# Reciprocal roots, residual updates, norms and transposes released per token tile

## What was changed

GpSimd computes each reciprocal root for one token tile at a time, as soon as the statistics of that tile are there, with one signal for each tile. VectorE waits for the root of tile t ahead of the residual update and the norm of tile t. TensorE's transposes run tile by tile: for each tile it waits for that tile's xn and writes its 128 columns into all four banks, and it signals a bank as filled with the second tile.

```diff
--- before.py
+++ after.py
@@ -726,9 +726,17 @@
                 signal_filled(mm, name)
 
             def transpose_h(w):
-                for j in range(4):
-                    pe.wait_ge(xn_ready, NT * (w + 1))
-                    transposes(("ht", w, j), [xn[:, t, c * P:(c + 1) * P] for c in (2 * j, 2 * j + 1) for t in range(NT)])
+                for t in range(NT):
+                    pe.wait_ge(xn_ready, NT * w + t + 1)
+                    for j in range(4):
+                        name = ("ht", w, j)
+                        if t == 0:
+                            wait_free(pe, name)
+                        for i in range(2):
+                            c = 2 * j + i
+                            mm = pe.transpose(bank(name)[:, i * TOK + t * P:i * TOK + (t + 1) * P], xn[:, t, c * P:(c + 1) * P], ident)
+                        if t == NT - 1:
+                            signal_filled(mm, name)
 
             def h_tile(k, t):
                 return hT[:, k, t * P:(t + 1) * P]
@@ -1360,19 +1368,26 @@
 
             link(pool.memset(half_neg[:, :], -0.5))
 
+            def inverse_root(out, squares, signal):
+
+                link(pool.tensor_scalar(out, squares, 1.0 / D, EPS, ALU.mult, ALU.add))
+                tell(pool.tensor_tensor(out, out, half_neg[:, 0:1], ALU.pow), signal)
+
             def x_rstd(w):
-                pool.wait_ge(ss_ready, NT * (w + 1))
-                link(pool.tensor_scalar(rstd[:, w, :], ss[:, w, :], 1.0 / D, EPS, ALU.mult, ALU.add))
-                tell(pool.tensor_tensor(rstd[:, w, :], rstd[:, w, :], half_neg[:, 0:NT], ALU.pow), rstd_ready)
+                for t in range(NT):
+                    pool.wait_ge(ss_ready, NT * w + t + 1)
+                    inverse_root(rstd[:, w, t:t + 1], ss[:, w, t:t + 1], rstd_ready)
 
             def y_rstd(w):
-                pool.wait_ge(ssy_ready, 4 * w + (2 if w == 3 else 4))
-                if w < 3:
-                    link(pool.tensor_tensor(rstdy[:, w, :], ssy[:, w, :, 0], ssy[:, w, :, 1], ALU.add))
-                    link(pool.tensor_scalar(rstdy[:, w, :], rstdy[:, w, :], 1.0 / D, EPS, ALU.mult, ALU.add))
-                else:
-                    link(pool.tensor_scalar(rstdy[:, w, :], ssy[:, w, :, 0], 1.0 / D, EPS, ALU.mult, ALU.add))
-                tell(pool.tensor_tensor(rstdy[:, w, :], rstdy[:, w, :], half_neg[:, 0:NT], ALU.pow), rstdy_ready)
+                for t in range(NT):
+                    if w < 3:
+                        pool.wait_ge(ssy_ready, 4 * w + 2 * t + 2)
+                        link(pool.tensor_tensor(rstdy[:, w, t:t + 1], ssy[:, w, t, 0:1], ssy[:, w, t, 1:2], ALU.add))
+                        squares = rstdy[:, w, t:t + 1]
+                    else:
+                        pool.wait_ge(ssy_ready, 4 * w + t + 1)
+                        squares = ssy[:, w, t, 0:1]
+                    inverse_root(rstdy[:, w, t:t + 1], squares, rstdy_ready)
 
             def head_rstd(g, t):
                 pool.wait_ge(fo_arg, NT * g + t + 1)
@@ -1558,8 +1573,8 @@
                 tt(out, value, hi.bitcast(F32), ALU.subtract).then_inc(lhs_lo, 1)
 
             def norm_x(w):
-                dve.wait_ge(rstd_ready, w + 1)
                 for t in range(NT):
+                    dve.wait_ge(rstd_ready, NT * w + t + 1)
                     tell(ts(xn[:, t, :], x[:, t, :], rstd[:, w, t:t + 1], None, ALU.mult), xn_ready)
 
             def modulate(w):
@@ -1588,8 +1603,8 @@
                             hand_over(tt(xn[:, t, cols], bank(name)[:, :], A[:, w % A_RING, cols], ALU.mult), name)
                         else:
                             link(tt(xn[:, t, cols], yout[:, t, cols], A[:, w % A_RING, cols], ALU.mult))
-                dve.wait_ge(rstdy_ready, w + 1)
                 for t in range(NT):
+                    dve.wait_ge(rstdy_ready, NT * w + t + 1)
                     tell(stt(out=x[:, t, :], in0=xn[:, t, :], scalar=rstdy[:, w, t:t + 1], in1=x[:, t, :], op0=ALU.mult, op1=ALU.add), x_ready)
```

## What the kernel has to compute

```python
def _rmsnorm(x, g):
    xf = x.astype(jnp.float32)
    y = xf * lax.rsqrt(jnp.mean(xf * xf, axis=-1, keepdims=True) + EPS) * g
    return y.astype(x.dtype)
...
    for layer in range(DEPTH):
        ...
        h = _rmsnorm(x, mix_pre_g[layer]) * (1.0 + sc1[:, None, :]) + sh1[:, None, :]
        if layer % 2 == 0:
            y = _even_mixer(h, positions, even_w_in[j], even_pool_w[j], even_pool_scale[j], even_w_out[j])
        else:
            y = _odd_mixer(h, odd_w_in[j], ...)
        x = x + gt1[:, None, :] * _rmsnorm(y, mix_post_g[layer])
        h = _rmsnorm(x, ffn_pre_g[layer]) * (1.0 + sc2[:, None, :]) + sh2[:, None, :]
        if layer % 2 == 0:
            y = _swiglu(h, even_ffn_w_gate[j], even_ffn_w_up[j], even_ffn_w_down[j])
        else:
            y = _moe(h, odd_router_w[j], ...)
        x = x + gt2[:, None, :] * _rmsnorm(y, ffn_post_g[layer])
    return x
```

## Where the time went without the edit

| what | value |
|---|---|
| device time, median of 3 executions (lowest, highest) | 1805.69 us (1803.09, 1809.99) |
| span of the profiled execution, first to last instruction | 1801.5 us |
| TensorE matmul busy | 1636.5 us (91%) |
| TensorE weight load busy | 1346.9 us (75%) |
| VectorE busy | 1468.4 us (82%) |
| ScalarE busy | 1110.8 us (62%) |
| GpSimd busy | 108.4 us (6%), 100 instructions |
| mean granted TensorE clock | 0.966 |
| chain that ended last | TensorE 80%, VectorE 10%, ScalarE 3%, issue 3% |

### Its profile

The page is one execution under the profiler, slowest core; times in us unless marked ns, Lnnn a source line. Parts: engine busy times, 40 slices in busy tenths (PEclk is TensorE's granted clock), DMA queues, the critical chain, the costliest instruction groups (busy, mean ns, idle before and its releaser), DMA issues.

```text
span 1801.5 us, 24404 instructions
## 1 busy us (share of the span) xinstructions
PE 1636.5 (91%) x7778; PEld 1346.9 (75%) x7778; DVE 1468.4 (82%) x1749; ACT 1110.8 (62%) x1287; POOL 108.4 (6%) x100
## 2 busy tenths in 40 slices
PE   1787999997989986699999999999999999999996
PEld 1565788885768776578788788788788788887884
DVE  5787988877574785579899899899899898998996
ACT  0454444444532522277788787788788787887884
POOL 0000000000341541000000000000000000000000
PEclk9999999998989988699999999999999999999998
DMA  9855888885410401179999899899899899898992
GB/s 351 275 211 199 290 294 308 317 308 164 140 48 25 163 1 35 60 267 362 351 335 364 317 366 371 305 368 373 310 368 366 306 374 365 314 372 307 371 375 84
DMA packets 215790, 489.99 MB, mean 272 GB/s; under 512 B 10300, under 2 KB 11816, under 8 KB 215592
## 3 DMA queue, kind: packets, MB, share of 16 engines
q1 hardware_dynamic: 210584, 482.63, 74.2%
q0 software_dynamic: 1152, 4.19, 0.7%
q10 hardware_dynamic: 3984, 2.30, 0.4%
HBM read 488.04 MB, written 1.05 MB: 271 GB/s over the span
## 4 chain that ended last, share of the span: by engine, by line
PE 80%; DVE 10%; issue 3%; ACT 3%; ACTq 1%; DMA 1%; POOL 1%; DVEq 0%; SPq 0%; POOLq 0%
PE bank L662 23%; PE bank L664 23%; PE bank L663 23%; PE bank L881 4%; PE bank L711 3%; DVE wl L1538 2%; PE bank L989 2%; PE bank L1019 1%; DVE scratch L1784 1%; DMA ring<-in_ada_w 1%; ACT wh L1078 1%; DVE scratch L1933 1%; DVE acc L1500 1%; DVE xres L1593 1%; PE bank L725 0%
## 5 line engine op out<-in xcount | busy, mean ns | idle before, releaser
L1078 ACT ACTIVATE wh<-ring 128x1024 fp32r<-128x1024 f32 x820 | 856.8, 1060 | 339.2 <-PE bank L664 329.7
L1538 DVE TENSOR_TENSOR wl<-ring,wh 128x1024 fp32r<-128x1024 f32 x820 | 964.7, 1222 | 122.8 <-ACT wh L1078 94.1
L662 PE MATMUL bank<-wh,LH 128*128 128x512 f32 x1376 | 552.7, 402 | 19.0 <-DVE wl L1538 8.6
L664 PE MATMUL bank<-wh,LL 128*128 128x512 f32 x1376 | 539.8, 392 | 0.0
L663 PE MATMUL bank<-wl,LH 128*128 128x512 f32 x1376 | 539.4, 392 | 0.0
L662 PEld LDWEIGHTS bank<-wh,LH 128*128 128x128 f32 x1376 | 260.6, 189 | 80.1 <-DVE wl L1538 17.0
L664 PEld LDWEIGHTS bank<-wh,LL 128*128 128x128 f32 x1376 | 260.4, 189 | 55.7
L663 PEld LDWEIGHTS bank<-wl,LH 128*128 128x128 f32 x1376 | 260.8, 190 | 53.8 <-issue 2.6
L662 PE MATMUL bank<-wh,actTh 128*128 128x512 f32 x560 | 219.9, 393 | 3.2 <-DVE wl L1538 1.6
L664 PE MATMUL bank<-wh,actTl 128*128 128x512 f32 x560 | 218.1, 390 | 0.0
L663 PE MATMUL bank<-wl,actTh 128*128 128x512 f32 x560 | 218.1, 389 | 0.0
(11 more groups left out here) (227 smaller groups left out, 1007.0 us busy)
## 6 DMA issues: line engine op xcount, KB each, us to landing
ring<-in_odd_moe_w_gate SPq DMA_DIRECT2D x112, 1024.0 KB, 7.3
ring<-in_odd_moe_w_up SPq DMA_DIRECT2D x112, 1024.0 KB, 7.2
ring<-in_odd_moe_w_down SPq DMA_DIRECT2D x112, 1024.0 KB, 7.1
ring<-in_ada_w SPq DMA_DIRECT2D x48, 1024.0 KB, 6.9
ring<-in_odd_w_in SPq DMA_DIRECT2D x16, 1024.0 KB, 5.3
ring<-in_even_ffn_w_gate SPq DMA_DIRECT2D x14, 1024.0 KB, 7.1
ring<-in_even_ffn_w_up SPq DMA_DIRECT2D x14, 1024.0 KB, 6.7
ring<-in_even_ffn_w_down SPq DMA_DIRECT2D x14, 1024.0 KB, 7.5
```

The lines of the kernel that those rows point to most:

```text
L662: pe.matmul(out, hi, wh[:, w, cols], start=start, stop=False)
L664: return pe.matmul(out, lo, wh[:, w, cols], start=False, stop=stop)
L1078: act.activation(wh[:, g % PARTS, :], w, ACT.Copy).then_inc(hi_ready, 1)
L1538: tt(wl[:, s, :], w, wh[:, s, :].bitcast(F32), ALU.subtract).then_inc(lo_ready, 1)
```

## A guess before measuring

A serial chain bounds the boundaries while TensorE idles. Savings of 3.6 + 2.0 + 0.8 = 6.4 us, about 1 us left out for stages waiting for transfers, gave 1800.2 us, range 1796.0 to 1805.5.

## Timing with the edit

The edit hardly moved the run time (-0.21%).

The changed kernel took 1806.80 us (median of 20 executions, 1800.02 to 1808.99); the kernel before 1809.56 us (median of 20, 1803.06 to 1811.64). The ratio is 0.9979, 95% interval 0.9970 to 0.9988: faster by 3.8 us (2.2 to 5.4), within 0.5%. The three executions known before had a median of 1805.69 us.

What follows compares the result with a forecast made beforehand.

Steps and rivals of the forecast that it cites:

- the boundary mechanism: Four boundaries before dense stages: tile 0 scaled and transposed without waiting for tile 1; transposes end about 179.5 instead of 181.7.
- 1.2 + 0.15: Boundary before a dense stage: first split operand about 1.2 us sooner, and a residual-update wait of 0.15 us goes.
- 2.0 + 0.67: Fourth boundary, near 740 us: route matmuls gain nearly the whole 2.0 us; the residual update loses its 0.67 us wait.
- the first boundary: One of three boundaries where the first split operand or modulation starts the dense stage: about 1.2 us gained.
- its unlikely slower ending: A dense stage stays at clock 0.50 for 5 us longer at two boundaries: gain gone, about 1811 us; slower: 0.05.
- The step that failed at the end of the program: Program end: VectorE goes from product to residual without a wait, so nothing is gained.
- A third step that failed: GpSimd: GpSimd's roots by tile: more small instructions stay off the path; no cost put into the sum.
- The term left out: Stages that later wait for transfers anyway: about 1 us left out of the 6.4 us sum.

## Afterwards

### Why the prediction was right on the boundaries and wrong on the sum

The prediction was 1800.2 us, 5.5 us less than the 1805.69 known then, with a range of 1796.0 to 1805.5. The change saved 3.8 us (ratio 0.9979, interval 0.9970 to 0.9988; 0.9985, 0.9970 to 1.0000, when measured again), and its median was 1806.80 us.

**The main cause.** Three terms make the outcome, read from traces cut into stretches: the four boundaries became 5.6 us shorter; the stretches behind them became 4.8 us longer because TensorE had half clock (1.2 instead of 2.4 GHz) for longer; and the end of the program became 2.1 us shorter, mostly for a reason that has nothing to do with token tiles. Net 2.9 us in that pair of traces, 2.7 with a second trace of the changed kernel. The executions bear out that a loss goes with the change: without one they would have shown 7.7 us, and their interval is 2.2 to 5.4.

**Right: the boundary mechanism.** The prediction said that tile 0 would be normed and transposed while tile 1's statistics were still coming, and that only part of this would reach the dense stage because every PSUM bank (the four that take the transposes) is completed by tile 1. So it was: the transposes ended about 2 us sooner, the dense stage began 1.10 and 1.21 us sooner at two boundaries (predicted 1.2, and 1.2 + 0.15), and ahead of the routing, where the last bank counts, 2.67 us (predicted 2.0 + 0.67).

**A term too large: the first boundary.** Predicted 1.2 us, measured 0.61. The prediction took it that TensorE could start tile 0's transposes as soon as tile 0 is scaled. But writing tile 0 into all four PSUM banks needs the last bank early, and at the first boundary VectorE empties it only behind the norm of tile 1: after six transposes 0.61 us passed before the next began, instead of 0.21, in both traces of the changed kernel. The rest is GpSimd's second root, 0.2 us later than the common one had come. Its first instruction took 0.49 us instead of 0.19, beside VectorE's norm of tile 0. With roots and norms by tile but the transposes as before, this boundary gained the same 0.64 us, so the transposes by tile gave nothing here; at the next two they gave 0.36 and 0.38.

**The step that failed: the clock.** The prediction had the shift of TensorE's clock only as its unlikely slower ending and put none of it into the sum. (It also priced that ending inconsistently: a gain of 5.5 us that is gone leaves 1805.7 us, not 1811.) The clock took most of the boundary gain back. Before, half clock ended as the dense stage began, and 35 matmuls were issued in the next 8 us; in the changed kernel 27 were, at a mean granted clock of 0.75, and a second trace shows the same (0.74). The expert routing took 25.83 us instead of 23.93 (1.7 us of it in its 32 route matmuls, 6.97 instead of 5.27), the dense SwiGLU 254.56 instead of 253.03, DeltaNet 277.59 instead of 276.63. With TensorE's idle time filled by matmuls of constants in both kernels, granted clock 1.00 behind the boundaries, routing and experts took the same time in both within 0.2 us. The change was worth 5.4 us there (0.9936 against 0.9966 of the time before), but these intervals are too wide to tell that from 3.8. The Trainium skill, "TensorE: Matmul & The Clock Gate", Part 1, says that the slow clock is the default and that activity releases it; the fillers, which do no useful work and made their kernel 6.2 us faster, agree.

**What of the clock is shown, and what is open.** The change opened a gap of 1.4 us between the transposes, which now end early, and the dense stage, which doesn't begin as much earlier. Three filler matmuls in this gap at three boundaries brought full clock to the start of both dense stages, 22.57 us of routing instead of 25.83, and a ratio of 0.9965. So filling the gap gives time back, 2.5 to 3.6 us by the middle values of intervals that overlap. It isn't the whole cause: with roots and norms by tile and the transposes as before there is no new gap, and the routing still took 25.80 us. Nor did filling the gap shorten the dense SwiGLU stretch (254.45 us), into whose end another 3.4 us of half clock fell. The filled kernel with the old order had the same (254.49 us), so the 1.5 us lost in the SwiGLU is half clock, but not shown to be the change's. What sets the moments at which the clock falls and rises wasn't settled, and only two traces of the old order stand against two of the new, and they come from different parts of a spread of 9 us.

**The step that failed at the end of the program.** The prediction said that nothing is gained there, as VectorE goes from product to residual without a wait. It had not looked further up the chain, where VectorE stood still for 2.96 and then 2.49 us at issue, waiting for no engine. In every kernel whose waits for the root stand inside the loop over the tiles, the second pause is gone. With these repeated waits alone, nothing started earlier, the end of the program (from the last four expert additions on) fell from 17.12 to 15.39 us and the kernel was 2.9 us faster (0.9984, interval 0.9970 to 0.9997). So 1.7 of the 2.1 us at the end come from the changed instruction stream of VectorE. Why the place of two waits does this is open. The Trainium skill, "Runtime: NRT & Kernel Launch", section Instruction fetch mechanics, describes instructions fetched in blocks and a stall where a branch leaves what has been fetched. The pauses stand right behind the program's last loop and branch, and the profile counts 33 packets on one instruction queue (q14) in both traces with the second pause and 32 in the six without it. Both fit, but nothing here ties a fetch to a pause. The other 0.4 us are the tile's own root.

**A third step that failed: GpSimd.** The prediction said that more small GpSimd instructions stay off the path. At the end of the program the last residual update waited 0.51 us for the last root, whose power took 1.59 us instead of 0.54. It ran beside VectorE's update of tile 0, which reads two full tiles from SBUF. At every boundary the first instruction of the second root of the norm took 0.40 or 0.49 us instead of 0.19, beside VectorE's norm of tile 0. The long idleness of GpSimd before the last roots is not the cause: where only the waits were repeated, the last power took 0.69 us after the same 1053 us without work, with nothing beside it.

**The term left out.** About 1 us was left out for stages that wait for transfers anyway. No run isolates it; in the filled kernels DeltaNet, routing and experts, at equal clock, took 0.6 us more with the change.

**The range.** It was laid around 1805.69 us, the median of three executions (1803.09 to 1809.99). Of 20 executions the median is 1809.56. Of the 6.6 us between forecast and measured median these 3.9 are the larger part, and they have nothing to do with the change. Executions of either kernel spread over 9 us, as the even mixer takes 106.6 to 115.4 us depending on how much of the attention falls into half clock (0.90 or 0.70 granted from 115 to 150 us), with or without the change. With a base of 1809.56, even the forecast saving of 5.5 us would have ended at 1804.1; the 3.8 us measured did not fit into a range that assumed the low base.

### What to carry to other kernels

Work that is started earlier on TensorE, but whose consumer does not start as much earlier, leaves a gap behind it: price the clock of the stretch behind the boundary as well as the wait in front of it, from the granted clock in the rows. Ask also who must first empty the buffers that an earlier start needs, and what will run beside the small instructions of another engine. When a change edits the instruction stream of an engine, look for issue pauses on the chain anywhere later in the program; a kernel with only the edit of the stream tells how much of the gain is that. When executions of the kernel before spread over 0.5%, give the saving as a difference and lay the range of the time around the whole spread.

### What the runs showed of the hardware that was not expected

- 116 calls of a matmul of constants that nobody reads (two records each in the trace; 85 ahead of the transposes, 11 behind them, 20 around the routing) made the kernel before faster: 0.9966. The 16 transposes of a boundary took 1.97 us at granted clock 1.00 and 3.6 us at 0.55.
- At the first boundary the trace grants 1.00 from 53 to 58 us, and yet the 16 transposes took 3.68 us, the pace of half clock elsewhere; behind fillers they took 1.91 us. The first dense matmuls behind them took 0.63 us each until 65 us, and then 0.39, with 1.00 granted throughout. Here the granted clock in the record doesn't match the pace.
- GpSimd's power of 128x1 values took 0.54 to 0.59 us at the boundaries, also beside VectorE's gate products from PSUM. At the end of the program it took 0.99 us beside gate products whose two operands both lie in SBUF, and 1.59 us beside the residual update, in every trace with roots by tile. The power of 128x2 values took 1.03 us beside such products and 0.69 us with nothing beside it, each after some 1053 us without work.
- Halving the elements of that power (128x2 to 128x1) only took it from 0.69 to 0.54 us at the boundaries.
